# Prompt attention and paged sample attention: two stages, or one stage run slot by slot

**Profiler page.** The page is one execution under the profiler, slowest core; times in us unless marked ns, Lnnn a source line. Parts: engine busy times, 40 slices in busy tenths (PEclk is TensorE's granted clock), DMA queues, the critical chain, the costliest instruction groups (busy, mean ns, idle before and its releaser), DMA issues. The chain is left out here.

```text
span 1982.1 us, 33606 instructions
## 1 busy us (share of the span) xinstructions
PE 1597.1 (81%) x12253; PEld 973.5 (49%) x12253; DVE 715.6 (36%) x1136; ACT 403.1 (20%) x713; POOL 281.3 (14%) x371
## 2 busy tenths in 40 slices
PE   5999999688888698888867999997993497888810
PEld 3444445544444465555637999894442332222200
DVE  2010106454444344333434464643445211111138
ACT  1000003033444122222203333330001010110111
POOL 0000002000000311111102131311222000100044
PEclk8999999867887799999977999998995599998955
DMA  8423421000000799999944545445110866685544
GB/s 317 135 91 123 143 97 28 1 1 0 0 0 1 243 384 387 387 387 387 387 177 117 144 119 140 122 132 182 64 64 27 286 202 225 201 268 199 181 170 148
DMA packets 240646, 330.27 MB, mean 167 GB/s; under 512 B 17772, under 2 KB 146429, under 8 KB 240534
## 3 DMA queue, kind: packets, MB, share of 16 engines
q1 hardware_dynamic: 215768, 278.13, 41.6%
q0 software_dynamic: 10000, 36.22, 5.1%
q10 hardware_dynamic: 14784, 14.68, 2.3%
HBM read 512.29 MB, written 24.30 MB: 271 GB/s over the span
## 5 line engine op out<-in xcount | busy, mean ns | idle before, releaser
L326 PE MATMUL ps<-w_w,g_arena 128*128 128x512 f32 x512 | 228.1, 604 | 8.0 <-issue 4.4
L1503 PE MATMUL ps<-mix_x_hi,mix_w_hi 128*128 128x352 f32 x576 | 188.2, 327 | 19.9 <-DVE mix_x_lo L1467 16.9
L1503 PE MATMUL ps<-mix_x_hi,mix_w_lo 128*128 128x352 f32 x576 | 186.7, 324 | 0.0
L1503 PE MATMUL ps<-mix_x_lo,mix_w_hi 128*128 128x352 f32 x576 | 186.5, 324 | 0.0
L1133 PE MATMUL ps<-g_ident,sat_k_pg 128*128 128x128 f32 x1024 | 128.8, 280 | 43.1 <-DMA sat_k_pg<-cache_k 39.2
L326 PEld LDWEIGHTS ps<-w_w,g_arena 128*128 128x128 f32 x512 | 97.5, 193 | 127.5 <-issue 126.2
L2168 PE MATMUL ps<-we_w_gu,ex_xT 128*32 128x512 f32 x1344 | 152.7, 606 | 7.4 <-DMA we_w_gu<-w_exp_up 6.4
L1133 PEld LDWEIGHTS ps<-g_ident,sat_k_pg 128*128 128x128 f32 x1024 | 113.7, 143 | 76.0 <-issue 70.4
L1545 DVE TENSOR_TENSOR mix_w_lo<-mix_w_raw,mix_w_hi 128x1024 fp32r<-128x1024 f32 x73 | 125.8, 1754 | 32.9 <-ACT mix_w_hi L1530 24.9
L1677 PE MATMUL ps<-mo_w_o,m_mT 128*128 128x512 f32 x256 | 115.6, 607 | 10.9 <-DMA mo_w_o<-w_o 10.9
L1102 ACT COPY sat_kT<-ps 128x512 f32<-128x512 f32 x128 | 73.5, 587 | 250.1 <-PE ps L1133 250.1
(11 more groups left out here) (384 smaller groups left out, 2021.7 us busy)
## 6 DMA issues: line engine op xcount, KB each, us to landing
we_w_gu<-w_exp_gate SPq DMA_DIRECT2D x168, 512.0 KB
we_w_dn<-w_exp_down SPq DMA_DIRECT2D x84, 1024.0 KB
we_w_gu<-w_exp_up ACTq DMA_DIRECT2D x160, 512.0 KB
sat_k_pg<-cache_k SPq DMA_DIRECT2D x256, 256.0 KB, 8.2
sat_v_pg<-cache_v SPq DMA_DIRECT2D x256, 256.0 KB, 8.2
mix_w_raw<-w_in SPq DMA_DIRECT2D x49, 512.0 KB
g_arena<-w_ada SPq DMA_DIRECT2D x16, 1024.0 KB
y_rows<-g_arena POOLq DMA_DIRECT2D x21, 512.0 KB, 6.5
```

The lines of the kernel that those rows point to most:

```text
L326: last = nc.tensor.matmul(ps[:, b, :], g.hT[:, k, t * P:(t + 1) * P], w[s][:, k, :], start=(k == 0), stop=(k == KD - 1))
L1503: last = nc.tensor.matmul(out, w[p][:, at], v[:, x, :], start=(i == 0 and k == 0), stop=(i == len(w_chunks) - 1 and k == 2))
```

**Starting point.**

| | before |
|---|---|
| time, median of 3 (us) | 1974.48 (1972.35 to 1978.37) |
| span of the profiled execution (us) | 1982.1 |
| PE busy (us, share) | 1597.1, 81% |
| DVE busy (us, share) | 715.6, 36% |
| ACT busy (us, share) | 403.1, 20% |
| DMA moved | 330.27 MB, mean 167 GB/s |

**Computes.**

```python
def _fox_prompt(q, k, v, logf):            # q, k, v: 1 x 1024 x 8 x 64
    cum = jnp.cumsum(logf, axis=1)
    ...
        sc = jnp.einsum('bqhd,bkhd->bhqk', qb, k).astype(jnp.float32) * scale
        sc = sc + cb.transpose(0, 2, 1)[..., None] - cum_k
        sc = jnp.where(kpos[None, :] <= qpos[:, None], sc, -jnp.inf)
        p = jax.nn.softmax(sc, axis=-1).astype(v.dtype)
        return jnp.einsum('bhqk,bkhd->bqhd', p, v)

def _fox_sample(q, k, v, logf, k_past, v_past, logf_past):   # past: 8 x 4096 x 8 x 64
    lp = logf_past.astype(jnp.float32)
    suffix = lax.cumsum(lp, axis=1, reverse=True) - lp
    ...
    s_past = jnp.einsum('bqhd,bkhd->bhqk', q, k_past).astype(jnp.float32) * scale
    s_past = s_past + cn_t[..., :, None] + suf_t[..., None, :]
    ...
    p = jax.nn.softmax(jnp.concatenate([s_past, s_new], axis=-1), axis=-1).astype(v.dtype)
    o = (jnp.einsum('bhqk,bkhd->bqhd', p[..., :p_len], v_past)
         + jnp.einsum('bhqk,bkhd->bqhd', p[..., p_len:], v))
```

**Change tried.** The two attention stages become one, `attend`. It has 64 slots, unrolled on every engine. Slot s does one unit of the prompt (one block of 128 queries of one head) and four pages of keys and four of values of the samples (a quarter of a sample unit), the values four slots behind the keys. `g.z` is given back before the stage: q is written to HBM in project_in too, and q, k and v come back from HBM by pairs of heads, with the decays put beside them by GpSimd. The sample decays are no longer matmuls: scans on VectorE and one matmul make a table, it is written to HBM and read back, four broadcast loads a sample unit, and VectorE adds it to the scores while it moves them from PSUM to SBUF. Buffers: page slots for keys go from 16 to 8, for values from 16 to 12, the transposed keys and the prompt scores from two buffers to one, the PSUM banks for page transposes from 4 to 2; the probabilities of the prompt are `prT` of two query blocks rather than four.

```diff
 def project_in(...):                        # GpSimd
+                for dst, dst_s, src, groups in (
+                        (g.q_rows[0:SEQ, :], g.q_rows[SEQ:T, :], g.z[:, 0, 0], NT),
+                        (io["new_k_prompt"][0, 0].rearrange(per_head),
...
-                pool.wait_ge(out, 4 * 16)
+                pool.wait_ge(out, 6 * 16)
-def attend_prompt(nc, io, g, ps):
-def attend_sample(nc, io, g, ps):
+def attend(nc, io, g, ps):
+    UNITS = 2 * PT
+    SLOTS = PAIRS * UNITS
+    QB, NPB = 2, 2
+    KS, VS = 8, 3
...
+            def _(sp):                       # SyncE
+                def keys(s, pages):
+                    for j in range(QUADS):
+                        n = QUADS * s + j
+                        if n >= KS:
+                            sp.wait_ge(t_full[j % 2], 2 * (s - KS // QUADS) + j // 2 + 1)
+                        sp.dma_start(k_pg[:, n % KS, :], k_pool[bass.ds(pages[j], 1)].rearrange("a p n -> (a p) n"))\
+                            .then_inc(k_in[n % KS], 16)
+                def values(s, pages):
+                    if s >= VS:
+                        sp.wait_ge(s_pv_done, s - VS + 1)
+                    if s == 1:
+                        sp.wait_ge(decay_out, 16 * 2 * H)
+                    if s == 2:
+                        sp.wait_ge(decays_staged[1], 1)
...
+                LATE = 4
+                for s in range(0, SLOTS + LATE, 2):
+                    if s == LATE:
+                        sp.wait_ge(later_ready, 1)
+                        for a in range(2):
...
+                                sp.dma_start(pages[h], later[:, a, h, :]).then_inc(decay_out, 16)
...
+                    for i in range(2):
+                        if s < SLOTS:
+                            keys(s + i, ahead[4 * i:])
+                        if s >= LATE:
+                            values(s - LATE + i, behind[4 * i:])
...
+            def _(pool):                     # GpSimd
+                for which, src in enumerate((q_src, k_src)):
+                    pool.dma_start(qka[:, which, :, 2:2 + 2 * HD], src[:, :, pair_columns(0)]).then_inc(qk_in[which], 16)
+                pool.dma_start(va[:], v_src[:, :, pair_columns(0)]).then_inc(v_rows_in, 16)
...
+                def load_decays(unit):
+                    if unit >= 2:
+                        pool.wait_ge(decayed, unit - 1)
+                    for j, at in quads:
+                        pool.dma_start(decay[at, unit % 2, :],
+                                       g.decays[QUADS * unit + j].unsqueeze(1).to_broadcast([H, DEC_S, 512]))\
+                            .then_inc(decay_in[unit % 2], 16)
...
+            def _(pe):                       # TensorE
+                def prompt_scores(s):
...
+                    if s:
+                        pe.wait_ge(exped, s)
...
+                def page_transposes(s, j):
+                    n, e, use = QUADS * s + j, j % 2, 2 * s + j // 2
+                    pe.wait_ge(k_in[n % KS], 16 * (n // KS + 1))
+                    if use:
+                        pe.wait_ge(t_copied[e], use)
...
+                for s in range(SLOTS + 1):
+                    if s < SLOTS:
+                        page_transposes(s, 0)
+                        page_transposes(s, 1)
+                        prompt_scores(s)
+                    if s and s % QUADS == 0:
+                        sample_turn(s // QUADS - 1)
+                    if s < SLOTS:
+                        page_transposes(s, 2)
+                        page_transposes(s, 3)
+                    if s:
+                        prompt_group(s - 1, 0)
+                    if s < SLOTS:
+                        sample_scores(s)
+                    if s and len(p_groups(s - 1)) == 2:
+                        prompt_group(s - 1, 1)
+                    if qk_of(s):
+                        qk_transposes(qk_of(s))
+                    if s >= QUADS:
+                        sample_values(s - QUADS)
+                    if pv_of(s):
+                        prompt_values(pv_of(s))
...
+            def _(dve):                      # VectorE
+                def copy_page(s, j):
+                    dve.wait_ge(t_full[0], 2 * s + j // 2 + 1)
+                    if s:
+                        dve.wait_ge(qk_done, s)
+                    nc.vector.tensor_copy(kT[:, :, j * P:(j + 1) * P], ps[:, 4, :].rearrange("p (c k) -> p c k", c=KC))\
+                        .then_inc(t_copied[0], 1)
+                def sample_max(unit):
...
+                    nc.vector.tensor_tensor(s_pr[:], ps[:, 6, :], decay[:, unit % 2, :], ALU.add).then_inc(decayed, 1)
+                    dve.wait_ge(decayed, unit + 1)
+                    nc.vector.tensor_reduce(nmax_all[:, unit:unit + 1], s_pr[:], AX.X, ALU.max, negate=True).then_inc(kept, 1)
...
+                for s in range(SLOTS + 1):
+                    if s < SLOTS:
+                        copy_page(s, 0)
+                    if s and pv_of(s - 1):
+                        read_turn(pv_of(s - 1))
+                    if s and s % QUADS == 0:
+                        sample_turned(s // QUADS - 1)
+                    if s < SLOTS:
+                        copy_page(s, 2)
+                        row_max(s)
+                    if qk_of(s):
+                        read_turn(qk_of(s))
+                    if s < SLOTS and s % QUADS == QUADS - 1:
+                        sample_max(s // QUADS)
+                    if s < SLOTS:
+                        scale(s)
+                    if s % QUADS == QUADS - 1 and s > QUADS:
+                        own_heads(s // QUADS - 1)
...
+            def _(act):                      # ScalarE
+                for s in range(SLOTS + 1):
+                    if s < SLOTS:
+                        copy_page(s, 1)
+                        copy_page(s, 3)
+                    if s:
+                        copy_group(s - 1, 0)
+                    if s < SLOTS:
+                        prompt_exp(s)
+                    if s and len(p_groups(s - 1)) == 2:
+                        copy_group(s - 1, 1)
+                    if s < SLOTS and s % QUADS == QUADS - 1:
+                        sample_exp(s // QUADS)
```

More of the change, by code:

```diff
@@ L626, in _, with qk_of, pv_of, p_groups @@
                         .then_inc(fT_copied, 1)
-def attend_prompt(nc, io, g, ps):
+def attend(nc, io, g, ps):
     HA = HD + 2
-    LAG, NPB = 3, 4
+    RA = 2 * HD + 4
+    PAIRS = H // 2
     UNITS = 2 * PT
[L638 to L652, removed]
+    SLOTS = PAIRS * UNITS
+    QB, NPB = 2, 2
+    NQ = PT // QB
+    UP, QUADS = 16, 4
+    R = H * DEC_S
+    KC = DA // P
+    SU = 2 * DEC_B
+    KS, VS = 8, 3
+    assert SLOTS == SU * QUADS
+    QK_AT = {0: (0, 1, 1, 0), 1: (0, 0, 0, 1), 2: (0, 0, 1, 1), 3: (0, 1, 0, 1), 4: (0, 1, 1, 1),
+             7: (1, 0, 0, 0), 9: (1, 1, 0, 0), 15: (1, 0, 1, 0)}
+    def qk_of(s):
+        ahead, *rest = QK_AT.get(s % UNITS, (PAIRS,))
+        return ("qk", s // UNITS + ahead, *rest) if s < SLOTS and s // UNITS + ahead < PAIRS else None
+    def pv_of(s):
+        it, u = s // UNITS, s % UNITS
+        if u == 0:
+            return ("pv", it - 1, NQ - 1) if it else None
+        return ("pv", it, u // (2 * QB) - 1) if u % (2 * QB) == 0 else None
+    first_qk = [("qk", 0, 0, 0, 0), ("qk", 0, 1, 0, 0), ("qk", 0, 0, 1, 0)]
+    turns = list(first_qk)
+    for s in range(SLOTS + 1):
+        turns += [x for x in (qk_of(s), pv_of(s)) if x]
+    turn_no = {x: n for n, x in enumerate(turns)}
+    def p_groups(s):
+        keys = s % UNITS // 2 + 1
+        return [(kb, min(4, keys - kb)) for kb in range(0, keys, 4)]
+    group_no = [0]
+    for s in range(SLOTS):
+        group_no.append(group_no[-1] + len(p_groups(s)))
     with ExitStack() as ctx:
-        m = Mem(nc, ctx, "pat")
-        qa, ka = m.sb("qa", [P, PT, 2, HA]), m.sb("ka", [P, PT, 2, HA])
+        m = Mem(nc, ctx, "att")
+        qka = m.sb("qka", [P, 2, PT, RA])
         va = m.sb("va", [P, PT, 2 * HD])
@@ L896, in attend_sample @@
[L896 to L911 removed]
+        k_pg, v_pg = m.sb("k_pg", [P, KS, DA]), m.sb("v_pg", [P, VS * QUADS, DA])
+        kT = m.sb("kT", [P, KC, QUADS * P])
+        s_pr, s_prT = m.sb("s_pr", [P, 512]), m.sb("s_prT", [P, 512])
+        decay = m.sb("decay", [P, 2, 512])
+        lf_pages = v_pg[:, 2 * QUADS:3 * QUADS, :].rearrange("p a n -> p (a n)").rearrange("p (a k h) -> p a k h", a=2, h=H)
@@ L966, in attend_sample, with pair_columns @@
         n_pool = io["cache_k"].shape[1]
-        m.start(t_full[0] + t_full[1] + t_copied + kT_used + s_done + exped + prT_done + pv_done + o_read + kept)
-        def pipeline(eng, unit):
-            unit(0, 0, None)
-            with eng.Fori(0, DEC_B - 1) as b:
-                unit(b, 1, (b, 0))
-                unit(b + 1, 0, (b, 1))
-            unit(DEC_B - 1, 1, (DEC_B - 1, 0))
+        tok = "(t p) n -> p t n"
+        q_src = g.q_rows[0:SEQ, :].rearrange(tok, p=P)
```

(134 more changed lines are left out.)

683 lines of the change are left out of this document (229 added, 454 removed).

**Predicted.** TensorE was to have the most work, 400 us at full clock; 64 slots at 7.0 us (448 us), 15 us for the table and about 10 us each for start and end gave about 480 against 636 us, so 1817 us, range 1765 to 1870.

**Outcome.** The edit saved 5.5% of the run time.

The kernel became faster: 1868.01 us as the median of 4 runs (1858.52 to 1876.17) against 1974.44 us for the kernel before in the same runs, a ratio of 0.9453 with a 95% interval from 0.9417 to 0.9489, or 106 us. The profiled execution had a span of 1856.6 us.

What follows compares the result with a forecast made beforehand.

Steps and rivals of the forecast that it cites:

- DMA leaves the path and TensorE has the most work: Merged attention stage: transfers run while the prompt computes; TensorE needs 400 us at full clock, 6.25 us a slot.
- 359 to 389 us for DMA: Merged stage transfers: near 339 us of pages plus an estimated 20 to 50 us for q, k, v and decays.
- the clock rises to nearly 1: Merged stage: the busy TensorE should keep a granted clock near 1, against 0.74 in the old prompt stage.
- the slot: Each of 64 merged slots: 7.0 us, 448 us in all, from an estimated VectorE chain of 6.5 us.
- the start: Beginning of the merged stage: about 10 us, besides about 15 us of stall in the first slots.
- the decay table: First slots of the merged stage: waiting for the sample decays stalls them for about 15 us.
- the end: Close of the merged stage: about 10 us remain; the old stage was read as ending at 1033 us.
- The sum: Whole merged stage: about 480 us, against 636 us before, from 397 to 1033 us.
- my 156: Attention as a whole: the saving in us from the merged stage lasting about 480 us against 636 before.
- The slow alternative: Merged slots: single buffers make one series over 10 us a slot, clock 0.74, 650 us, time 2010 us; slower 0.04.
- Behind the attention: Stages after the attention: everything there only moves, with some 156 us saved before it.

**Why the forecast had the right sign and too large a gain.**

I had forecast 1817 us with a range from 1765 to 1870. It came out at 1868 us, a gain of 106 us instead of 157. That the median lies inside the range, by 1.9 us, is in part luck: two of the four runs (1872.17 and 1876.17 us) lie outside it, and nearly every term below was too small in the same direction.

**The main cause of the gain.** In the merged stage the time is TensorE's work, not the transfers, and TensorE has less of it, since the matmuls that added the sample decays are gone, and does it at a granted clock of 0.97. Four measurements carry this. With the page loads all but removed from the merged kernel, the stage behind the attention starts 0.1 us earlier, so the page transfers hold nothing. With these decay matmuls added again as extra work it starts 48.2 us later, so their removal is worth that much of the 113.3 us by which it had come forward; taken out of the kernel before, where the page transfers set the pace at a DMA share of 1.03, the same matmuls were worth nothing (0.4 us later). And in the kernel before, with idle stretches of the prompt stage filled by 192 useless transposes, the granted clock there rose from 0.74 to 0.97, and the stage behind the attention started 37.8 us earlier although TensorE had more to do. 48 + 38 = 86 of 113 us; the two were measured in different arrangements, so the sum is a guide.

The traces give a second account, an estimate from busy time times granted clock. It needs two more stretches of the kernel before, between its two stages and at the end (us of the stretch, busy time of PE, PEld, DVE, ACT and POOL, granted clock, DMA share, GB/s):

```profile
646.00:665.00 19.00, 5.01 (x24) 4.07 (x24) 4.68 (x15) 1.28 (x1) 7.58 (x14) 0.56 0.66 229
...
1004.00:1047.00 43.00, 25.73 (x257) 13.88 (x249) 16.89 (x31) 1.64 (x4) 0.31 (x2) 0.65 0.25 89
```

TensorE's work at full clock was 161 (prompt) + 3 (between) + 294 (samples) + 17 (end) = 474 us, rounded from 474.3, in the 660 us of the two old stages. It was 2 (before the first slot) + 21 (up to 460 us) + 386 (up to 903 us) + 12 (end) = 422 us, from 421.8, in the 550 us of the new one: 52 us less work, about what the decay matmuls were. Being below full clock cost 545.1 - 474.3 = 70.8 us before and 448.3 - 421.8 = 26.5 us after, 44 us less. Idle time fell from 115 to 102 us, 13 us less; the 14 idle us between the two old stages are gone, but the first page transposes of the new stage start only at 412.5 us, where the old stages had their first matmul at 397.5. The three make the 110 us by which the stages became shorter; the remaining 3 us of the 113 are an earlier begin. So the gain is in about equal parts less work and a higher clock, and a small part is idle time.

**Right: DMA leaves the path and TensorE has the most work.** I had worked out 400 us of TensorE at full clock. The merged stage has 398.0 x 0.97 = 386 us in slots 4 to 63 (460 to 903 us) and 27.2 x 0.79 = 21 us in slots 0 to 3 (413 to 460 us), 407 us. My 359 to 389 us for DMA were too little: its share adds up to 0.80 x 550 = 440 us. That is still under the length of the stage, and taking the pages away gained nothing.

**Right: the clock rises to nearly 1.** It was 0.97 in slots 4 to 63. I had not said how much of the gain hangs on it. Prompt work alone in the new slots ran at 0.64 and took 336 us, 88 us more than in the old stage; with the sample work between the prompt's steps the same slots ran at 0.97. The Trainium skill says in "TensorE: Matmul & The Clock Gate", "What's actually happening", that "the default state is throttled, and activity releases the throttle", with 1.2 and 2.4 GHz as the two levels. By this rule added work in idle stretches can shorten a kernel, and the filled prompt stage agrees: 209 us against 248. The trace of the kernel before agrees only in part, as its clock also stood at 0.50 through stretches in which TensorE was busy for 6.00 of 6 us.

**Too small, and for the wrong reason: the slot.** I took 7.0 us; slots 4 to 63 took 443 / 60 = 7.4 us, 23 us more in all. I had built the slot as a chain of steps on VectorE of 6.5 us, of which the steps with a measured duration (two page copies, the maximum, the exponential) make only 2.9. In the trace VectorE is the one that waits (104.7 us for page transposes in that stretch), and TensorE is busy for 6.6 us of each 7.4; of its 45 idle us, 32 are the wait for page transposes to be copied out. So the pace is TensorE's work plus these waits and not VectorE's chain, and that 7.0 came so near to 7.4 is in part luck.

**Too small: the start.** I took about 10 us to the first slot, 15 us for the decay table and 28 us for four slots, 53 us. From 397 us on, the point where I let the stage begin, it took until 460 us, 63 us. The table itself was sized well: without it the next stage starts 18.6 us earlier, against my 15. What I left out is that the first page transposes come only at 412.5 us, after GpSimd has built its constants, and that those slots ran at a clock of 0.79.

**Too small: the end, on both sides.** I took 10 us; from the end of the slots at 903 us to the last matmul of the stage at 933 us it is 30 us, for the last values and the merge of partial results. I also read the old stage as ending at 1033 us when its last matmuls came at 1047 us, which hid 14 of those 20 us.

**The sum.** My terms add to 10 + 15 + 448 + 10 = 483 us and not to 480. With 10 us too little for the start, 23 for the slots, 20 for the end and these 3, the stage lasted 56 us longer than I said, 536 us from 397 to 933; the old one lasted 14 us longer than I said. So the gain in the attention was 42 or 43 us smaller than my 156. The slow alternative that I had priced at 2010 us, 64 slots of over 10 us each in 650 us, was not added up right either: with the same 35 us for table, start and end it comes to 2023 us. It did not happen.

**Behind the attention.** I let everything behind it only move. The start of the next stage moved by 113.3 us and the median time by 106.4, which is 7 us of the missing gain. The expert stage took between 301 and 315 us in the profiles of kernels that compute all outputs, and the four runs of the kernel after spread from 1858.5 to 1876.2 us. Why, stays open.

**What to carry to other kernels.**

Ask of two stages that are to be laid over each other not how much idle time they have, but which engine's total work remains, and at which clock: here idle time of TensorE fell by 13 us and its busy time by 97. Work that costs nothing beside a saturated DMA (the decay matmuls) costs most of its time once the transfers are off the path (0 us in the one arrangement, 48 us in the other), so each part has to be judged in the arrangement where it will run. Where the granted clock of the busiest engine sags after short waits, filling those waits can be a gain of its own, here 37 us, and a cheap experiment tells how large it is.

**What the runs showed of the hardware.**

192 transposes of 128 x 128 with unused results made a kernel of 1975 us 37 us faster, with a granted clock of 0.97 instead of 0.74 in one stage. In the kernel before, the clock stayed at 0.50 for some 27 us of each pair of heads (worked out from stretches of 6 us) while TensorE was busy without a gap for most of it, so being busy again did not bring the clock back at once. Page traffic at 311 GB/s beside full slots did not slow the engines: with 24 GB/s and a DMA share of 0.08 instead of 0.92, the busy time in 400 us was 358.97 us instead of 359.37 on TensorE, 230.62 instead of 230.56 on VectorE and 148.55 instead of 148.56 on ScalarE.
